# Transposes of gathered rows and activations on VectorE in 32x32 squares, with expert weight rows stored to match, in a one-core decoder layer

## The chip, the cores and the metric

The kernel runs on one core of one Trainium2 chip. The metric is the device time of one execution in microseconds; the time of the kernel before is the median of three runs. Its profile is one more execution. Line numbers L... are those of the kernel before unless the text says otherwise.

## What is computed

One decoder layer on 512 tokens of width 1024: two groups of attention heads, a projection, a LayerNorm, and then a mixture of 32 experts, four per token. The change touches the experts alone:

```
logits = h @ w_router + b_router;  top 4 experts per token, softmax gate weights
for every expert e, with its tokens' rows x (in blocks):
    gt = minimum(x @ w_gate[e] + b_gate[e], 7.0)
    up = clip(x @ w_up[e] + b_up[e], -7.0, 7.0)
    y  = (gt * sigmoid(1.702 * gt) * (up + 1.0)) @ w_down[e] + b_down[e]
x = LayerNorm(alpha * x + (1 + gate2) * sum of weighted y)
```

w_gate, w_up and w_down are 1024 x 1024 in f32, 12.6 MB for each expert and 403 MB for all.

## The kernel before

Attention, projection, first LayerNorm and router take the span up to about 488 us. Then the experts are worked off in **items**. An item is one expert with up to 32 of its tokens; here there are 82 items for 32 experts. `xg` holds an item's gathered rows as 128 x 256: partition 32j + t has quarter j of token t's row. Item m uses one of two weight buffers in `arena`, the even items buffer 0 and the odd items buffer 1, each with 16 rows for gate and up (k = 0 to 7, two each) and 8 for down (q = 0 to 3, two each).

TensorE (`item_body`, L1128) does for item m: gate and up products k = 0 to 3 (`gate_up`, L1065), two 128x128 transposes of the activations of the item before (`activations_transposed`, L1074), k = 4 and 5, the first half of the down products of the item before, k = 6 and 7, two 128x128 transposes of the next item's gathered rows (`rows_transposed`, L1045), the slot products, and the second half of the down products of the item before. Both kinds of transposes go to PSUM and ScalarE copies them to `hTe` and `actT` in SBUF (`rowsT`, L1309; `activationsT`, L1320).

VectorE (`body`, L1797) does for each item the clamps, the gating, and the work for later items: `moved_on`, `slot_values` (which makes the index list of a later gather), `one_hot`, `scatter_indices`, `weighted`. GpSimd issues a gather of rows (`gather`, L660) and a scatter with addition of the weighted results (`scatter`, L676). Ahead of the loop it issues two scatters to nowhere (`nowhere`, L670), the second of which waits for the first to land, and then the first gather.

SyncE issues all weight loads from one queue, in program order. `gate_up_load` (L441) takes 128 consecutive source rows of 4 KB to 128 partitions, 512 KB; `down_load` (L451) takes 256 consecutive rows, 1 MB. Parts of the first two experts are loaded during attention and router; each of the other 30 experts is loaded in a loop (L538) in which every part waits until the last item of the expert that it replaces has used the part (`s_gu`, `s_a`, `s_dn`, `s_c`). In that loop a load also has 12 rows of biases, in two DMAs (`bias_load`, L456).

Of the kernel before, what the change touches and what calls it, by code (L numbers as in the profile page):

```python
# [10 lines left out]
P = 128  # L11
QT = T // P
KC = D // P
# [46 lines left out]
def build_layer(nc, a, out):  # L60
# [4 lines left out]
    with ctx:  # L65
# [154 lines left out]
        hTe = ms[:, 1280:1536].rearrange("p (c t) -> p c t", c=2)  # L220
        actT = ms[:, 1536:1792].rearrange("p (c t) -> p c t", c=2)
# [86 lines left out]
        s_tx, s_xe = sem("rows_transposed"), sem("rowsT_ready")  # L308
        s_a, s_gdr, s_sig, s_urd = sem("gate_up_done"), sem("gate_read"), sem("sigmoid_ready"), sem("up_read")
        s_pr, s_act = sem("gated_ready"), sem("activations_ready")  # L310
        s_tb, s_at, s_c, s_yb = sem("activations_transposed"), sem("activationsT_in_sbuf"), sem("down_done"), sem("y_weighted")
# [43 lines left out]
        def _(sp):  # L355
# [228 lines left out]
        def _(pool):  # L584
# [75 lines left out]
            def gather(ready, free):  # L660

                pool.wait_ge(s_idx, ready)
                if free is not None:
                    pool.wait_ge(s_tx, free)
# [39 lines left out]
        def _(pe):  # L704
# [340 lines left out]
            def rows_transposed():  # L1045

                for c in range(2):
                    last = nc.tensor.transpose(bank[2][:, c * P:(c + 1) * P], xg[:, c * P:(c + 1) * P], ident)  # L1048
                last.then_inc(s_tx, 1)

# [14 lines left out]
            def gate_up(b, k, landed):  # L1065

                pe.wait_ge(s_wg[k], landed)
                for j in range(4):
                    last = nc.tensor.matmul(two(bank[0][strip(j), :]), hTe[:, k % 2, strip(k // 2)],  # L1069
# [3 lines left out]

            def activations_transposed(ready):  # L1074

                pe.wait_ge(s_act, ready)
                for c in range(2):
                    last = nc.tensor.transpose(bank[3][:, c * P:(c + 1) * P], sgm[:, c * P:(c + 1) * P], ident)  # L1078
                last.then_inc(s_tb, 1)
# [6 lines left out]
            def down(b, q, landed):  # L1086

                pe.wait_ge(s_wd[q], landed)
                for c in range(2):
                    for j in range(4):  # L1090
                        last = nc.tensor.matmul(bank[1][strip(j), 0:256], actT[:, c, strip(q)], DN(b, q, c)[:, quarter(j)],  # L1091
# [15 lines left out]
            pe.wait_ge(s_g, 16)  # L1107
            rows_transposed()
# [10 lines left out]
            pe.wait_ge(s_g, 32)  # L1119
            rows_transposed()  # L1120
# [7 lines left out]
            def item_body(m, b):  # L1128
# [9 lines left out]
                for k in (1, 2, 3):  # L1138
                    gate_up(b, k, here)
                activations_transposed(m + 1)  # L1140
                for k in (4, 5):
                    gate_up(b, k, here)
# [3 lines left out]
                pe.wait_ge(s_g, m * 16 + 32)  # L1146
                rows_transposed()
# [9 lines left out]
            activations_transposed(n_items + 1)  # L1157
# [5 lines left out]
        def _(act):  # L1163
# [145 lines left out]
            def rowsT(transposed):  # L1309

                act.wait_ge(s_tx, transposed)
                nc.scalar.activation(hTe.rearrange("p c t -> p (c t)"), bank[2][:, 0:256], ACT.Copy).then_inc(s_xe, 1)

# [6 lines left out]
            def activationsT(transposed):  # L1320

                act.wait_ge(s_tb, transposed)
                nc.scalar.activation(actT.rearrange("p c t -> p (c t)"), bank[3][:, 0:256], ACT.Copy).then_inc(s_at, 1)  # L1323

            act.wait_ge(s_tables, 1)
            rowsT(1)
            n_items = act.value_load(ends_i[0:1, 0:1], min_val=NE, max_val=NX)
            sigmoid(1, 1)
            rowsT(2)
            activationsT(1)  # L1330
            with act.Fori(1, n_items) as m:
# [556 lines left out]
```

## Time and profile before

| | us |
|---|---|
| median of 3 runs | 1762.57 (1762.42 to 1765.37) |
| the profiled execution | 1760.31 |
| its span | 1758.5 |
| TensorE busy in the span | 1503.2 (85%) |
| DMA, mean over the span | 278 GB/s |

A span is the time from the first to the last instruction. "Idle before" or "waited for" names what ended the idle time of an engine. "GB/s" and "DMA share" are those of all 16 DMA engines together.

### The profile page before, as it was taken

The page shows a single profiled execution, that of the slowest core. Times are in us where ns is not written, and L with a number is a line of the kernel's source. Part 1 is how long each engine was busy: PE and PEld are TensorE (multiplying, and loading weights), DVE is VectorE, ACT ScalarE, POOL GpSimd, SP SyncE. Part 2 cuts the span into 40 slices and gives each one's busy share as a digit, 9 for nine tenths or more (in the row PEclk, how much of TensorE's full clock was granted, in tenths as well). Part 3 has the DMA queues.
Part 4 walks back from the last instruction along what each step waited for, and adds up shares of the span by engine and source line. Part 5 has one row for each costly group of instructions (what it writes and reads, how often), then busy time and mean ns, then how long its engine had stood idle before and what let it go on. Part 6 is the DMA issues. An engine that isn't in the chain of part 4 may idle for free. (4 is left out here: it accounts for less than half of the span.)

```text
span 1758.5 us, 39756 instructions
## 1 busy us (share of the span) xinstructions
PE 1503.2 (85%) x14015; PEld 593.0 (34%) x14020; DVE 621.9 (35%) x2319; ACT 250.7 (14%) x690; POOL 294.1 (17%) x220
## 2 busy tenths in 40 slices
PE   7999989889549956878879998998999998989883
PEld 4444445545313311222323332332333332323221
DVE  1147865566823211222222322322233232322224
ACT  1012255630100000000000000000000000000002
POOL 0010001115312210111111221211212111111111
PEclk8999889999679987999999998998999998989887
DMA  9721346741556999999997699769888859295994
GB/s 348 178 85 35 112 163 245 222 171 42 225 201 227 404 404 408 401 405 405 370 406 281 238 346 404 290 233 407 324 301 308 301 216 389 81 405 177 402 405 157
DMA packets 178906, 488.94 MB, mean 278 GB/s; under 512 B 40376, under 2 KB 59892, under 8 KB 177845
## 3 DMA queue, kind: packets, MB, share of 16 engines
q1 hardware_dynamic: 162740, 471.63, 69.6%
q0 software_dynamic: 16128, 16.82, 4.9%
q8 instruction: 22, 0.36, 0.1%
q14 instruction: 16, 0.12, 0.0%
HBM read 474.60 MB, written 17.96 MB: 280 GB/s over the span
## 5 line engine op out<-in xcount | busy, mean ns | idle before, releaser
L1069 PE MATMUL banks<-arena,master 128*32 128x512 f32 x5248 | 674.3, 627 | 147.8 <-DMA arena<-in_w_up 64.7
L1091 PE MATMUL banks<-arena,master 128*32 128x256 f32 x5248 | 339.6, 389 | 2.6 <-DVE master L1780 2.6
L1800 DVE TENSOR_SCALAR master<-banks 128x256 f32<-128x256 f32 x82 | 34.8, 424 | 819.0 <-PE banks L1069 819.0
L1069 PEld LDWEIGHTS banks<-arena,master 128*32 128x32 f32 x5248 | 142.8, 111 | 465.9 <-issue 263.9
L666 POOL DMA_INDIRECT master<-moe_input,misc x84 | 93.8, 1116 | 913.6 <-DVE misc L1768 892.8
L1091 PEld LDWEIGHTS banks<-arena,master 128*32 128x32 f32 x5248 | 156.3, 111 | 141.5 <-issue 59.6
L682 POOL DMA_INDIRECT moe_output<-master,misc x82 | 129.7, 1582 | 101.2 <-issue 97.5
L1323 ACT ACTIVATE master<-banks 128x256 f32<-128x256 f32 x82 | 31.4, 383 | 589.5 <-PE banks L1078 589.5
L831 PE MATMUL banks<-arena 128*128 128x512 f32 x256 | 112.6, 595 | 0.0
L1748 DVE TENSOR_SCALAR master<-cbias 128x128 bf16<-128x128 f32 x340 | 95.0, 343 | 44.5 <-issue 43.9
L1318 ACT ACTIVATE master<-master 128x256 f32<-128x256 f32 x82 | 34.2, 417 | 532.6 <-DVE master L1800 532.6
L1501 DVE CUSTOM_DVE_ANT_0 arena<-banks,master 128x128 f32<-128x128 f32 (+3 forms) x96 | 46.0, 480 | 64.4 <-PE banks L919 63.9
L831 PEld LDWEIGHTS banks<-arena 128*128 128x128 f32 x256 | 47.9, 190 | 60.5 <-issue 59.4
L1272 ACT ACTIVATE arena<-arena,misc 128x128 f32<-128x128 f32 (+3 forms) x96 | 53.1, 554 | 61.7 <-DVE misc L1501 61.7
L991 PE MATMUL banks<-arena 128*128 128x512 f32 x128 | 57.4, 606 | 1.5 <-DVE arena L1595 1.5
L929 PE MATMUL banks<-cst,arena 128*128 128x128 f32 x240 | 41.4, 310 | 13.7 <-ACT arena L1280 11.2
L1048 PE MATMUL banks<-cst,master 128*128 128x128 f32 x166 | 36.6, 303 | 14.4 <-DMA master<-moe_input,misc 14.4
L919 PE MATMUL banks<-arena 64*128 64x128 f32 (+3 forms) x192 | 44.0, 538 | 3.5 <-DVE misc L1501 3.2
L1048 PEld LDWEIGHTS banks<-cst,master 128*128 128x128 f32 x166 | 16.8, 141 | 83.2 <-issue 68.7
L929 PEld LDWEIGHTS banks<-cst,arena 128*128 128x128 f32 x240 | 29.3, 156 | 37.9 <-issue 23.5
L1078 PEld LDWEIGHTS banks<-cst,master 128*128 128x128 f32 x164 | 16.9, 144 | 72.4 <-issue 72.0
L1805 DVE TENSOR_TENSOR master<-master 128x256 f32<-128x256 f32 x82 | 34.9, 425 | 18.1 <-ACT master L1318 18.1
(312 smaller groups left out, 1265.1 us busy)
## 6 DMA issues: line engine op xcount, KB each, us to landing
arena<-in_w_gate SPq DMA_DIRECT2D x256, 512.0 KB, 12.1
arena<-in_w_up SPq DMA_DIRECT2D x256, 512.0 KB, 14.9
arena<-in_w_down SPq DMA_DIRECT2D x128, 1024.0 KB, 14.0
arena<-in_w_ada SPq DMA_DIRECT2D x12, 2048.0 KB, 13.0
arena<-in_x SPq DMA_DIRECT2D x2, 2048.0 KB, 8.5
arena<-in_w_in SPq DMA_DIRECT2D x2, 2048.0 KB, 10.2
master<-bias_by_distance SPq DMA_DIRECT2D x16, 256.0 KB, 4.5
arena<-in_w_in SPq DMA_DIRECT2D x8, 256.0 KB, 4.2
```

The costliest lines, as they stand in the source:

```text
L666: pool.indirect_dma_start(xg, None, h2_d, bass.IndirectOffsetOnAxis(ap=idx_g, axis=0), bounds_check=4 * T - 1, oob_is_err=False).then_inc( ...
L682: pool.indirect_dma_start(acc_d, bass.IndirectOffsetOnAxis(ap=idx_s, axis=0), yb, None, bounds_check=4 * T - 1, oob_is_err=False, compute_ ...
L831: last = nc.tensor.matmul(b[:, :], w_in[:, k, where:where + P], hT[:, k, :], start=(k == 0), stop=(k == KC - 1))
L919: nc.tensor.matmul(bank[(2 * s + half) % 3][:, 0:n], lhs, rhs, start=not masked, stop=True).then_inc(s_S, 1)
L929: last = nc.tensor.transpose(bank[3 + half][:, kb * P:(kb + 1) * P], Sb[:, s % 4, half, kb * P:(kb + 1) * P], ident)
L991: last = nc.tensor.matmul(bank[1 + 2 * (q % 2) + n][:, :], mixT[:, k, q * P:(q + 1) * P], w_out[:, k, n * 512:(n + 1) * 512], start=(k == ...
L1048: last = nc.tensor.transpose(bank[2][:, c * P:(c + 1) * P], xg[:, c * P:(c + 1) * P], ident)
L1069: last = nc.tensor.matmul(two(bank[0][strip(j), :]), hTe[:, k % 2, strip(k // 2)], arena[:, 24 * b + 2 * k:24 * b + 2 * k + 2, quarter(j)] ...
L1091: last = nc.tensor.matmul(bank[1][strip(j), 0:256], actT[:, c, strip(q)], DN(b, q, c)[:, quarter(j)], start=(q == 0 and c == 0), stop=(q = ...
L1272: nc.scalar.activation(Sb[:, s % 4, u % 2, 0:n], Sb[:, s % 4, u % 2, 0:n], ACT.Exp, scale=-1.0, bias=umin[:, u:u + 1], accum_out=usum[:, u ...
L1501: nc.vector.tensor_tensor_reduce(out=Sb[:, s % 4, half, 0:n], in0=bank[u % 3][:, 0:n], in1=biases, scale=1.0, scalar=3e38, op0=ALU.add, op ...
L1748: nc.vector.tensor_scalar(OH[:, q, :].rearrange("p (j t) -> p j t", j=4), iota4, posr[:, q, e], backv, ALU.subtract, ALU.is_equal)
```

## The change

1. The two pairs of transposes leave TensorE, and their copies leave ScalarE. VectorE does each with one instruction over 128 x 256 that transposes every 32x32 square by itself, straight from SBUF to SBUF. In `hTe[:, k, :]` partition 32j + c then holds column 256j + 32k + c of the tokens, and for `actT` likewise with two columns side by side.
2. The weights have to lie in the same order: part k of gate and up now takes rows 256j + 32k + p (j = 0 to 3, p = 0 to 31), and part q of down rows 256j + 64q + 2p + c (c = 0, 1). The source of a gate or up load is now walked as 4 x 32 x 1024 elements, the four runs of 32 rows lying 1 MB apart, and the destination as 128 x 1 x 1024. A down load is walked as 4 x 32 x 2048 at the source (runs of 8 KB) and 128 x 1 x 2048 at the destination. Bytes and number of loads are the same.
3. VectorE transposes the next item's rows first thing after the gate and up products are done, ahead of the clamps, and waits there for the gather. It transposes the activations behind the gating, and waits there for the down products of the item before (`s_c`); its later work is queued behind both.
4. GpSimd issues the first gather ahead of the two scatters to nowhere, and each later one between them.

```diff
-        hTe = ms[:, 1280:1536].rearrange("p (c t) -> p c t", c=2)
-        actT = ms[:, 1536:1792].rearrange("p (c t) -> p c t", c=2)
+        hTe = ms[:, 1280:1536].rearrange("p (k t) -> p k t", k=KC)
+        actT = ms[:, 1536:1792].rearrange("p (q c t) -> p q c t", q=4, c=2)
...
-                src = a["w_up" if m else "w_gate"][0, e, k * P:(k + 1) * P, :]
-                sp.dma_start(dst, src.rearrange("a p n -> p (a n)")).then_inc(s_wg[k], 16)
+                src = a["w_up" if m else "w_gate"][0, e].rearrange("a (j k p) n -> k j p (a n)", j=4, p=GT)[k]
+                sp.dma_start(dst, src).then_inc(s_wg[k], 16)
...
-                sp.dma_start(arena[:, rows2, :], a["w_down"][0, e, 256 * q:256 * q + 256, :].rearrange("a (c p) n -> p (a c) n", p=P)).then_inc(s_wd[q], 16)
+                sp.dma_start(arena[:, rows2, :], a["w_down"][0, e].rearrange("a (j q p c) n -> q j p (a c) n", j=4, q=4, c=2)[q]).then_inc(s_wd[q], 16)
...
-            for n in range(2):
-                nowhere(n)
             gather(1, None)
+            nowhere(0)
             gather(2, 1)
+            nowhere(1)
             gather(3, 2)
...
+            def rows_transposed(landed):
+
+                dve.wait_ge(s_g, landed)
+                nc.vector.transpose(hTe.rearrange("p k t -> p (k t)"), xg).then_inc(s_xe, 1)
+
+            def activations_transposed(ready, free):
+
+                dve.wait_ge(s_act, ready)
+                dve.wait_ge(s_c, free)
+                nc.vector.transpose(actT.rearrange("p q c t -> p (q c t)"),
+                                    sgm.rearrange("p (q t c) -> p q c t", q=4, c=2)).then_inc(s_at, 1)
...
-            def body(m):
+            def body(m, here, landed):
                 dve.wait_ge(s_a, m + 1)
+                rows_transposed(here)
                 dve.wait_ge(s_pr, m + 1)
...
                 nc.vector.tensor_tensor(sgm, sgm, ucl, ALU.mult).then_inc(s_act, 1)
+                activations_transposed(m + 2, m + 1)
                 moved_on(m + 2, m + 2, m * 2 + 4, m + 1)
...
-                dve.wait_ge(s_c, m + 1)
-                scatter_indices(m + 3, m * 16 + 16)
+                scatter_indices(m + 3, landed)
```

TensorE, in the loop, one item. Before (L1078 are the activations' transposes, L1048 the rows', L1091 down, L1069 gate and up):

```order
L1063 MATMUL banks<-misc,cst 32x512 x4
L1069 MATMUL banks<-arena,master 32x512 x12
L1078 MATMUL banks<-cst,master 128x128 x2
L1069 MATMUL banks<-arena,master 32x512 x8
L1097 ISA
L1091 MATMUL banks<-arena,master 32x256 x8
L1084 MATMUL banks<-misc,cst 32x256 x4
L1091 MATMUL banks<-arena,master 32x256 x8
L1069 MATMUL banks<-arena,master 32x512 x8
L1146 ISA
L1048 MATMUL banks<-cst,master 128x128 x2
```

And in the change, with its own line numbers (L1063 gate and up, L1078 down):

```order
L1057 MATMUL banks<-misc,cst 32x512 x4
L1063 MATMUL banks<-arena,master 32x512 x20
L1084 ISA
L1078 MATMUL banks<-arena,master 32x256 x8
L1071 MATMUL banks<-misc,cst 32x256 x4
L1078 MATMUL banks<-arena,master 32x256 x8
L1063 MATMUL banks<-arena,master 32x512 x8
```

The two pairs of transposes are gone, and with them the wait for the gather on TensorE (L1146).

VectorE, start of the work for one item. Before (L1800 and L1802 are the clamps, L1805 and L1808 the gating):

```order
L1800 TENSOR_SCALAR master<-banks 128x256
L1802 TENSOR_SCALAR master<-banks 128x256
L1805 TENSOR_TENSOR master<-master 128x256
L1807 REGISTER_ALU
L1808 TENSOR_TENSOR master<-master 128x256
L1756 COPY misc<-misc 128x6
```

In the change:

```order
L1711 ISA
L1712 STREAM_TRANSPOSE master<-master 128x256
L1778 TENSOR_SCALAR master<-banks 128x256
L1780 TENSOR_SCALAR master<-banks 128x256
L1783 TENSOR_TENSOR master<-master 128x256
L1785 REGISTER_ALU
L1786 TENSOR_TENSOR master<-master 128x256
L1718 STREAM_TRANSPOSE master<-master 128x256
L1732 COPY misc<-misc 128x6
```

One transpose stands ahead of the clamps and one behind the gating.

SyncE, in the load loop, the last gate and up part and the first down part. Before:

```order
L449 DMA arena<-in_w_gate 128x1024
L449 ISA
L449 DMA arena<-in_w_up 128x1024
L559 REGISTER_ALU
L454 ISA
L454 DMA arena<-in_w_down 128x2x1024
```

In the change:

```order
L449 DMA arena<-in_w_gate 128x1x1024
L449 ISA
L449 DMA arena<-in_w_up 128x1x1024
L559 REGISTER_ALU
L454 ISA
L454 DMA arena<-in_w_down 128x1x2048
```

The order of the loads is the same; the form of every weight load is another.

## Rows read from the trace of the kernel before

**Rows 1.** The page: span, TensorE, DMA share in 40 slices, SyncE's queue

```profile
span 1758.5 us, 39756 instructions
...
DMA  9721346741556999999997699769888859295994
...
q1 hardware_dynamic: 162740, 471.63, 69.6%
```

**Rows 2.** Stretches: length, each engine's busy time, PEclk, DMA share, GB/s

```profile
600.00:860.00 260.00, 196.85 (x2044) 63.13 (x2040) 56.71 (x252) 17.07 (x58) 37.87 (x28) 0.90 1.03 404
...
666.04:697.80 31.76, 19.65 (x176) 5.24 (x172) 4.05 (x18) 1.19 (x4) 2.70 (x2) 0.73 1.03 407
...
730.27:762.96 32.69, 25.57 (x268) 8.15 (x260) 8.10 (x36) 2.38 (x8) 5.40 (x4) 0.93 1.03 404
```

**Rows 3.** Who waited for whom, from 650 us: total, times, longest

```profile
PE banks L1069 <- DMA arena<-in_w_up: 59.5, 54, 2.1
...
PE banks L1069 <- DMA misc<-bias_parts: 40.5, 8, 10.2
```

**Rows 4.** Timeline of TensorE in one item: start, length, line, operation, count

```profile
1116.42 0.44 PE L1078 MATMUL banks<-cst,master 128*128 128x128 f32 x2
1116.79 1.92 PE L1069 MATMUL banks<-arena,master 128*32 128x512 f32 x16
...
1122.45 0.44 PE L1048 MATMUL banks<-cst,master 128*128 128x128 f32 x2
1122.72 0.24 PE L1042 MATMUL banks<-cbias,master 128*128 128x6 bf16 x4
```

**Rows 5.** First and last of 30 loads in the loop; first and last of 82 clamps

```profile
544.73 0.38 SPq L449 DMA_DIRECT2D arena<-in_w_gate  x1
...
1675.40 0.36 SPq L449 DMA_DIRECT2D arena<-in_w_gate  x1
...
514.96 0.42 DVE L1800 TENSOR_SCALAR master<-banks 128x256 f32<-128x256 f32 x1 [7.22 <-PE banks L1069]
...
1723.68 0.42 DVE L1800 TENSOR_SCALAR master<-banks 128x256 f32<-128x256 f32 x1 [8.18 <-PE banks L1069]
```

**Rows 6.** Timeline of VectorE: a square transpose in the router, a clamp

```profile
483.92 0.20 DVE L1685 STREAM_TRANSPOSE arena<-arena 32x32 f32<-32x32 f32 x1
...
1109.29 0.42 DVE L1800 TENSOR_SCALAR master<-banks 128x256 f32<-128x256 f32 x1 [7.81 <-PE banks L1069]
```

**Rows 7.** All gathers of GpSimd (its line L666): time from issue to landing

```profile
DMA to landing us min/median/max: 2.2/5.8/6.2
```

**Rows 8.** Timeline ahead of the first item, GpSimd and TensorE

```profile
498.47 1.08 POOL L666 DMA_INDIRECT master<-moe_input,misc  x1 [0.30 <-issue]
504.34 0.69 PE L1048 MATMUL banks<-cst,master 128*128 128x128 f32 x2 [14.39 <-DMA master<-moe_input,misc]
```

**Rows 9.** DMA views of 940 to 992 us (one load) and 9 to 30 us

```profile
q1 hardware_dynamic: 3440, 12.60, 61.6%
...
DMA packets 1269, 8.88 MB, mean 423 GB/s; under 512 B 64, under 2 KB 64, under 8 KB 309
```

**Rows 10.** Timeline of SyncE's issues from attention to the loop, and VectorE at 329 us

```profile
293.68 0.35 SPq L449 DMA_DIRECT2D arena<-in_w_gate  x1
...
315.18 0.81 SPq L357 DMA_DIRECT2D master<-bias_by_distance  x2
329.46 0.29 DVE L1501 CUSTOM_DVE_ANT_0 arena<-banks,master 128x128 f32<-128x128 f32 x1 [0.24 <-DMA master<-bias_by_distance]
...
454.07 0.36 SPq L449 DMA_DIRECT2D arena<-in_w_gate  x1
...
473.53 0.35 SPq L449 DMA_DIRECT2D arena<-in_w_gate  x1
...
487.85 13.19 SPq L454 DMA_DIRECT2D arena<-in_w_down  x8
```

**Rows 11.** Timeline of the tail: the last item's down products begin to be awaited

```profile
1724.00 1.93 PE L1091 MATMUL banks<-arena,master 128*32 128x256 f32 x32
```

More of the change, by code:

```diff
@@ L307, in build_layer @@
         s_g, s_sc = sem("gathered"), sem("scattered")
-        s_tx, s_xe = sem("rows_transposed"), sem("rowsT_ready")
+        s_xe = sem("rows_transposed")
         s_a, s_gdr, s_sig, s_urd = sem("gate_up_done"), sem("gate_read"), sem("sigmoid_ready"), sem("up_read")
         s_pr, s_act = sem("gated_ready"), sem("activations_ready")
-        s_tb, s_at, s_c, s_yb = sem("activations_transposed"), sem("activationsT_in_sbuf"), sem("down_done"), sem("y_weighted")
+        s_at, s_c, s_yb = sem("activations_transposed"), sem("down_done"), sem("y_weighted")
         s_al = [sem(f"moe_output{q}_loaded") for q in range(QT)]
@@ L663, in gather @@
                 if free is not None:
-                    pool.wait_ge(s_tx, free)
+                    pool.wait_ge(s_xe, free)
                 pool.sem_inc(s_past, 1)
@@ L1043, in slots @@
                 last.then_inc(s_rtm, 1)
[L1045 to L1049, printed above, removed]
             def strip(j):
@@ L1068, in gate_up @@
                 for j in range(4):
-                    last = nc.tensor.matmul(two(bank[0][strip(j), :]), hTe[:, k % 2, strip(k // 2)],
+                    last = nc.tensor.matmul(two(bank[0][strip(j), :]), hTe[:, k, :],
                                             arena[:, 24 * b + 2 * k:24 * b + 2 * k + 2, quarter(j)],
@@ L1072, in gate_up @@
                 last.then_inc(s_a if k == KC - 1 else s_gu, 1)
[L1074 to L1079, printed above, removed]
             def down_bias(b):
@@ L1090, in down @@
                     for j in range(4):
-                        last = nc.tensor.matmul(bank[1][strip(j), 0:256], actT[:, c, strip(q)], DN(b, q, c)[:, quarter(j)],
+                        last = nc.tensor.matmul(bank[1][strip(j), 0:256], actT[:, q, c, :], DN(b, q, c)[:, quarter(j)],
                                                 start=(q == 0 and c == 0), stop=(q == 3 and c == 1))
@@ L1137, in item_body @@
                 gate_up_bias(b)
[L1138 to L1141, printed above, removed]
+                for k in range(1, 6):
                     gate_up(b, k, here)
@@ L1318, in sigmoid @@
                 nc.scalar.activation(sgm, gcl, ACT.Sigmoid, scale=1.702).then_inc(s_sig, 1)
-            def activationsT(transposed):
-                act.wait_ge(s_tb, transposed)
-                nc.scalar.activation(actT.rearrange("p c t -> p (c t)"), bank[3][:, 0:256], ACT.Copy).then_inc(s_at, 1)
             act.wait_ge(s_tables, 1)
-            rowsT(1)
             n_items = act.value_load(ends_i[0:1, 0:1], min_val=NE, max_val=NX)
             sigmoid(1, 1)
-            rowsT(2)
-            activationsT(1)
             with act.Fori(1, n_items) as m:
+                act.wait_ge(s_sig, m)
                 nc.scalar.activation(warm, moe_cst[:, M_J:M_J + 1], ACT.Sigmoid)
                 sigmoid(m + 1, m + 1)
-                rowsT(m + 2)
-                activationsT(m + 1)
+            act.wait_ge(s_sig, n_items)
             nc.scalar.activation(warm, moe_cst[:, M_J:M_J + 1], ACT.Sqrt)
@@ L1793, in _ @@
             moved_on(1, 1, 2, 2)
+            rows_transposed(16)
             slot_values(2, 3)
@@ L1812, in body @@
                 one_hot(e)
-                dve.wait_ge(s_c, m + 1)
-                scatter_indices(m + 3, m * 16 + 16)
-            body(0)
+                scatter_indices(m + 3, landed)
+            body(0, 32, 32)
             with dve.Fori(1, n_items) as m:
-                body(m)
+                body(m, m * 16 + 32, m * 16 + 16)
                 weighted(m + 3, m * 16 + 16)
```

10 lines of the change are left out of this document (removed).

## The prediction, made before the changed kernel was run

> **What bounds the kernel now.** I read the page first. TensorE is busy for 85% of the span, but the DMA share stands at 9 in some slices and at 2 to 7 in others [rows 1]: the expert stage has two limits that take turns. The table of stretches shows one of them. From 600 to 860 us the DMA share is 1.03 at 404 GB/s while TensorE works only 197 of 260 us; there the loads set the pace, at one expert in 31.76 us when one item runs beside the load and 32.69 us when two do [rows 2]. The waits agree: TensorE's waits for up weights and for biases that are queued behind weights sum to 100 us [rows 3]. The other limit is TensorE's own row of work: an undisturbed item takes 12.7 or 13.3 us by turns, and the transposes stand in that row [rows 4]. To see which limit holds where, I laid the 82 item starts beside the 30 loads of the loop [rows 5].
>
> **TensorE and VectorE, part by part.** The two pairs of transposes hold TensorE for 0.37 us (1116.42 to 1116.79) and 0.27 us (1122.45 to 1122.72) [rows 4]; with a little less switching between shapes I take 0.74 us an item, 0.6 and 0.85 as bounds. VectorE's new instruction is not in the trace in this size. A square of 32 columns takes 0.20 us, a clamp of 256 columns 0.42 us [rows 6]; I take 0.45 us, bounds 0.4 and 1.6 (eight squares). VectorE transposes the rows right behind the gate and up products, and TensorE comes for them only after slot products and down products, 2.2 to 3 us later, so this is hidden up to about 1.5 us. The activations' transpose waits for the down products of the item before, which end at about that time; the later work of VectorE, with the index list among it, moves back by 0.9 us, and the gather behind it on GpSimd too. The gather is issued 3.6 us behind the first clamp, lands 5.8 us later [rows 7] and has over 3 us left, so this is hidden too.
>
> **First gather.** It was issued at 498.47 us, behind two scatters, and TensorE waited for it until 504.34 [rows 8]. Issued at 491.5, right behind its index list, it frees TensorE some 7.8 us earlier (6 to 8.5).
>
> **The weight loads.** They look like a mere renaming of rows, but their form changes, and this term decides. How many of the 16 DMA engines does a load use? The trace tells by its completion writes. Between 940 and 992 us one expert is loaded: 3440 packets on SyncE's queue [rows 9]. The data are 16 x 128 + 4 x 256 + 2 x 12 = 3096; the rest, 344, is 20 x 16 + 2 x 12. So a load of 128 rows ends with 16 completions and one of 12 rows with 12. The whole run has 162,740 packets on that queue [rows 1]. The code's 820 loads and stores have 149,885 descriptors, which leaves 12,855 completions: 754 x 16 (16, 32, 64 or 128 rows outermost), 65 x 12 (12 rows) and 11 for the single load of 33 rows, exactly. Eleven divides 33, and 16 doesn't. So the engines share out the outermost dimension in equal parts, and their number is the largest up to 16 that divides it.
>
> In the change the outermost dimension of every weight load is 128 at the destination and 4 at the source. No load of the trace has two sides that differ, so the price is bounded by 16 engines (only the destination counts) and 4 (both must be divided). I take 4: the 33-row load shows that the split is by equal shares of whole outermost steps and never by single rows, and a source of 4 outermost steps has no sixteenth part. Nor does a row name the engines; between the same four each time and a set that wanders I take the same, since nothing in a load says where to begin.
>
> The Trainium skill, "DMA: Bandwidth & Descriptors", section "Why a DMA increments its semaphore by 16 and not by 1", states this rule for both sides together, and that SyncE's loads use the lowest-numbered engines. On 12 and 33 rows this trace agrees; on unequal sides and on which engines no run here shows it yet. By that rule the sum is the one below, and against it, were only the destination to count, it is that of the first rival.
>
> On 16 engines the weights of one expert take 31.76 less the 0.93 of one item's gather and scatter (32.69 - 31.76), or 30.8 us. On four they take 4 x 30.8 = 123.2. The down rows now come in runs of 8 KB; the early stretch that is mostly such runs moved 423 GB/s against 404 [rows 2, 9], which on a third of the bytes saves 1.9. The items' own traffic adds 0.93 x 80/30 = 2.5. Sum 123.8 us a load; bounds 115 (a lone engine somewhat faster than in a crowd) and 132.
>
> **Before the loop.** A load of 512 KB takes 5.13 us on four engines, 1 MB 10.3 or a little less. Eight are issued at 293.68 [rows 10] and hold these four until 335. Behind them stand 4 MB of w_out and then the bias table that was issued at 315.18 and that VectorE awaited at 329.46 (0.24 us then) [rows 10]; now it lands near 348, and attention is late by 19 us (10 to 30). The eight loads of 454.07 begin at 473 and end at 514, the rows of the third and fourth token block behind them reach memory by 516, the first gather follows, the six loads of 473.53 end at 547, the eight down loads of 487.85 [rows 10] at 629. Only then can the fourth item begin, whose first product asks for the first load of the loop: 636 us instead of 544.73 [rows 5].
>
> **The loop.** TensorE needs 26 us for two items, a load 124, so every load runs behind the one before unless no item asks for it in time. A load is asked for by the last item r on the slots that it refills, and by the new weights item r + 2 is the first. If the next r is up to three items on, it comes before the load has ended: no gap. That is so for 21 of 29. Four items on (5 times) it comes after TensorE has used the load's last part, about 6.5 us of empty engines (landing 1.8, down products and the next gate product 2.7, issue 2); five (twice) adds an item, 19 us, six (once) 31.5. Together 32.5 + 38 + 31.5 = 102 us. All that the transposes and the gather ahead gain is inside these waits.
>
> **Sum.** 636 + 30 x 123.8 + 102 = 4452 at the end of the last load. From the down products that await it the span had 34.5 us to go (1724.00 to 1758.5) [rows 11, 1]; 1.8 for the landing and 1 for VectorE's transpose behind it, and somewhat less since a few queue sums above count completions four times that come once (20 a load, 0.1 to 0.3 us a load, I take 4 in all): 4452 + 37 - 4 = 4485. The profiled execution lay 1.8 us over its span, the median another 2.3 over that; I keep 4485 as forecast of the median: two and a half times the time before.
>
> **Rivals.**
> (a) Only the destination counts, all 16 engines work, and the change does what it says. Then 0.74 us is gained only in items that TensorE sets. Between a load that is late and the next, I count 36 of 82 items outside the loads' shadow: 26.6 us, and 2 us for single transposes behind a stall. From 545 to 860 us and in six later pairs of loads (the request of the first to the last gate part of the second) the queue keeps its own time, and a faster TensorE only waits longer. The 8 KB runs give 4 to 7 us there, the first gather 7.8. Sum 42: 1721 us (1705 to 1745). For it: the stretch with 423 GB/s read rows that lie 24 KB apart, so distance alone costs nothing [rows 9]. Against: the 33-row load. This one ends faster than before. It decides at the number of engines: with 8 a load would take 63 us and the kernel near 2600, so only 16 is on this side.
> (b) Four engines a load, but another four each time. SyncE issues several loads ahead, so the engines would be nearly full: 1740 us, 1715 to 1820. Nothing in the trace speaks for a turning set.
> (c) VectorE's transposes cost 1.6 us each on all 16 engines' terms: TensorE then waits 0.1 to 1 us an item, and 1721 becomes 1740 to 1790. The 0.20 us square speaks against it; it is part of (a)'s spread.
>
> **Chances.** Four engines, the same ones: 0.86. Rival (a) with (c): 0.11. Rival (b): 0.03. About 0.2% (3.5 us) is what a measurement of this kernel can tell from no change. Slower by more: 0.86 plus 0.01 of (b) and (c), 0.87; within: 0.01; faster: 0.12. The range is for the likeliest case alone, since that holds over 8 in 10: 30 loads by 115 to 132 us are -264 and +246, and the start adds 10 either way; 4230 to 4750.
>
> **What would show it.** In the profile after, the expert stage has a DMA share near 0.26 and about 103 GB/s; a load of the loop starts every 124 us; SyncE's queue has 12 completions fewer for each of 640 weight loads and 512 packets fewer for each expert's down rows, 162,740 - 7,680 - 16,384 = 138,676; TensorE's share falls to about a third, nearly all its waits naming weights; the late bias table shows near 329 us. The square transpose should read 0.45 us and no pair of transposes stand on TensorE. If the DMA share is 1.0 in the expert stage and the stalls last 12 us as before, the split was by the destination and (a) holds. If a load takes about 62 us, eight engines worked. If it takes 124 but the sum is off by 50 or more, my count of the gaps is wrong.

## The result: 4489.9 us against 1762.7

| | before | after |
|---|---|---|
| median, us | 1762.71 | 4489.86 (4489.47 to 4494.82, 4 runs) |
| ratio | 1 | 2.548, 95% interval 2.544 to 2.551 |
| the profiled execution's span, us | 1758.5 | 4488.0 |
| DMA, mean over the span | 278 GB/s | 109 GB/s |

The change makes the kernel two and a half times as slow. The forecast was 4485 us (4230 to 4750). The page of the profile after: the span, TensorE, the DMA share and GB/s in 40 slices, SyncE's queue, and VectorE's two new instructions.

```profile
span 4488.0 us, 38938 instructions
...
PE 1817.2 (40%) x13689; PEld 596.2 (13%) x13690; DVE 682.2 (15%) x2484; ACT 203.4 (5%) x525; POOL 293.6 (7%) x220
...
DMA  7244222222222222222222222222222222222223
GB/s 225 78 158 132 117 100 107 106 106 106 105 107 107 107 107 107 108 106 99 108 100 107 107 100 100 105 108 102 106 108 107 93 106 80 107 107 90 106 107 115
...
q1 hardware_dynamic: 138676, 471.60, 26.8%
...
L1712 DVE STREAM_TRANSPOSE master<-master 128x256 f32<-128x256 f32 x83 | 37.0, 445 | 3075.9 <-PE banks L1063 3057.3
...
L1718 DVE STREAM_TRANSPOSE master<-master 128x256 f32<-128x256 f32 x82 | 36.5, 445 | 385.0 <-PE banks L1078 384.0
```

The reader should see three things. The DMA share stands at 2 through the whole expert stage, where it was up to 9 [rows 1]. The same 471.6 MB go through SyncE's queue, but in 138,676 packets, to the packet the number that four engines for every weight load give. And VectorE's transposes take 0.445 us each, 73.5 us for all 165 in a span of 4488, while TensorE's waits in the expert stage name weights and biases, as the next lines show.

Who waits in the expert stage, from 650 us on (total, times, longest):

```profile
PE banks L1063 <- DMA arena<-in_w_up: 1523.8, 208, 10.3
PE banks L1078 <- DMA arena<-in_w_down: 487.0, 67, 9.5
PE banks L1063 <- DMA misc<-bias_parts: 437.2, 16, 47.4
```

These three lines are 2448 us of waiting for weights and for the biases queued behind them; the two that stood in [rows 3] were 100 us. Steady work, and two of the stretches without loads (length, busy times, granted clock, DMA share, GB/s):

```profile
900.00:1400.00 500.00, 123.69 (x856) 28.50 (x856) 31.61 (x135) 3.72 (x12) 18.88 (x14) 0.55 0.26 107
2117.80:2124.60 6.80, 6.36 (x46) 1.23 (x41) 2.86 (x15) 0.00 (x0) 1.92 (x2) 0.56 0.11 22
...
3782.20:3813.10 30.90, 29.36 (x332) 9.57 (x327) 12.46 (x55) 1.24 (x4) 6.50 (x5) 0.94 0.11 15
```

0.26 of 16 engines is four engines, and 107 GB/s over them is 25.7 GB/s for each: a lone engine is no slower and hardly faster than one in the crowd before (404 GB/s over 16 x 1.03 is 24.5) [rows 2]. SyncE issues ahead: the last down loads of the loop were issued by 4415.1 us, and the last packet of them ended at 4450.0, the work of four engines for over three loads of 1 MB. Had outstanding loads taken different engines, the share would be above a quarter.

### The profile page after: what moved, and what is told of

It is laid out like the page before. It is cut to its first block and busy times, and to the rows that moved or that the text cites. A ratio compares the mean times of both kernels' runs of the same rounds, so it can differ in the third digit from the quotient of the medians.

```text
span 4488.0 us, 38938 instructions
## 1 busy us (share of the span) xinstructions
PE 1817.2 (40%) x13689; PEld 596.2 (13%) x13690; DVE 682.2 (15%) x2484; ACT 203.4 (5%) x525; POOL 293.6 (7%) x220
## 3 DMA queue, kind: packets, MB, share of 16 engines
q1 hardware_dynamic: 138676, 471.60, 26.8%
## 5 line engine op out<-in xcount | busy, mean ns | idle before, releaser
L1063 PE MATMUL banks<-arena,master 128*32 128x512 f32 x5248 | 886.4, 794 | 2012.5 <-DMA arena<-in_w_up 1533.8
L1078 PE MATMUL banks<-arena,master 128*32 128x256 f32 x5248 | 474.1, 504 | 533.1 <-DMA arena<-in_w_down 525.8
L1712 DVE STREAM_TRANSPOSE master<-master 128x256 f32<-128x256 f32 x83 | 37.0, 445 | 3075.9 <-PE banks L1063 3057.3
L1063 PEld LDWEIGHTS banks<-arena,master 128*32 128x32 f32 x5248 | 154.7, 127 | 2553.5 <-DMA arena<-in_w_up 2273.9
L666 POOL DMA_INDIRECT master<-moe_input,misc x84 | 93.2, 1110 | 3636.0 <-DVE misc L1744 3550.3
L1078 PEld LDWEIGHTS banks<-arena,master 128*32 128x32 f32 x5248 | 185.0, 138 | 768.7 <-DMA arena<-in_w_down 548.0
L1718 DVE STREAM_TRANSPOSE master<-master 128x256 f32<-128x256 f32 x82 | 36.5, 445 | 385.0 <-PE banks L1078 384.0
L948 PE MATMUL banks<-arena 128*64 128x128 f32 x480 | 39.9, 299 | 0.2 <-ACT arena L1257 0.2
L1756 DVE SCALAR_TENSOR_TENSOR master<-banks,misc,cst 128x256 f32<-128x256 f32 x82 | 38.9, 474 | 2.1 <-PE banks L1078 2.1
L1057 PE MATMUL banks<-misc,cst 12*32 12x512 bf16 x328 | 37.7, 450 | 0.0
L1783 DVE TENSOR_TENSOR master<-master 128x256 f32<-128x256 f32 x82 | 34.9, 425 | 18.1 <-ACT master L1290 18.1
L1786 DVE TENSOR_TENSOR master<-master 128x256 f32<-128x256 f32 x82 | 34.8, 425 | 2.9
```

Source lines behind the costliest of these rows:

```text
L666: pool.indirect_dma_start(xg, None, h2_d, bass.IndirectOffsetOnAxis(ap=idx_g, axis=0), bounds_check=4 * T - 1, oob_is_err=False).then_inc( ...
L948: last = nc.tensor.matmul(bank[5 + p % 2][half_of(half), q * P:(q + 1) * P], v, PT[:, s % 3, half, kb * P:(kb + 1) * P], start=begins and ...
L1063: last = nc.tensor.matmul(two(bank[0][strip(j), :]), hTe[:, k, :], arena[:, 24 * b + 2 * k:24 * b + 2 * k + 2, quarter(j)], start=(k == 0) ...
L1078: last = nc.tensor.matmul(bank[1][strip(j), 0:256], actT[:, q, c, :], DN(b, q, c)[:, quarter(j)], start=(q == 0 and c == 0), stop=(q == 3 ...
```

## Experiments

Each kernel ran beside the kernel before on the same chip. Most were timed once. Seven times of the kernel before lie within 0.3% and four of the kernel with 16 groups within 1.1%, so among the slow kernels a difference of 1% says nothing. Against the kernel before, the differences are of 16% and more, except for three kernels that were timed in several rounds.

### How many engines: 4, 8 or 16 groups

The first kernel keeps everything of the change but walks the source as 16 groups of 8 rows instead of 4 of 32; the second as 8 groups of 16.

```diff
-  a["w_up" if m else "w_gate"][0, e].rearrange("a (j k p) n -> k j p (a n)", j=4, p=GT)[k]
+  a["w_up" if m else "w_gate"][0, e].rearrange("a (j k p) n -> k j p (a n)", j=16, k=KC)[k]
-  a["w_down"][0, e].rearrange("a (j q p c) n -> q j p (a c) n", j=4, q=4, c=2)[q]
+  a["w_down"][0, e].rearrange("a (j q p c) n -> q j p (a c) n", j=16, q=4, c=2)[q]
```

> The changed kernel, with one thing altered: every weight load walks its source as 16 groups of 8 rows (or of 8 pairs of rows, down) that lie 256 KB apart, where the changed kernel walks 4 groups of 32 that lie 1 MB apart. The groups take other rows of the expert's matrices than the products want, so the output is another; all sizes, transposes, waits and orders are those of the changed kernel. Theory: the number of engines is the largest up to 16 that divides the outermost dimension of both sides; with 16 and 128 that is 16, and the kernel takes the 1721 us of rival (a), 1705 to 1745, with a DMA share of 1.0 in the expert stage. Rival: rows far apart (in runs of 4 and 8 KB) are slow in themselves; then it stays near 4490. Second rival: a source of three dimensions is slow in itself, whatever its outermost one; then it stays near 4490 too.

> The changed kernel with 8 groups of 16 rows at the source, 512 KB apart, in place of 4 groups of 32; the rows taken are again not those that the products want. Theory: 8 engines. The weights of an expert took 122.9 us with about 2.5 of items' traffic in it, so on 8 engines (122.9 - 2.5)/2 + 2.5 = 62.7 us; the first load of the loop near 575 us, 30 x 62.7 = 1881, empty stretches 100 as measured on four engines, tail 39: 2595 us (2520 to 2680), DMA share about 0.5 and 205 GB/s. Rival (the destination alone counts, and distance made the slowness): no halving; by distance about 4490.

Measured: 2186.07 us with 16 groups (ratio 1.241, interval 1.235 to 1.248), 2697.47 us with eight, which is just above the range of its theory. The queue's line on the page of each, 16 groups first:

```profile
q1 hardware_dynamic: 146356, 471.63, 81.4%
```

```profile
q1 hardware_dynamic: 141236, 471.61, 46.7%
```

With 12 (or 4) completion writes more than in the changed kernel for each of the 640 weight loads, the counts are 138,676 + 7,680 = 146,356 and 138,676 + 2,560 = 141,236, as read. So 16, 8 and 4 groups run on 16, 8 and 4 engines, exactly. The kernel with eight moved, in a stretch of loads,

```profile
1020.00:1060.00 40.00, 17.12 (x108) 2.99 (x100) 2.86 (x15) 0.00 (x0) 2.69 (x2) 0.58 0.53 211
```

twice what four did. But with 16 engines the time is 2186 us where all theories that knew only the number of engines said 1721. The engines are busy and slow. Of the three theories on record the first has half of its statement right, and both rivals are refuted as causes of the 4490 us. A second effect is left to find.

### The form alone, with the rows where they were

```diff
-                sp.dma_start(dst, src.rearrange("a p n -> p (a n)")).then_inc(s_wg[k], 16)
+                sp.dma_start(dst, src.rearrange("a (p j) n -> j p (a n)", j=4)).then_inc(s_wg[k], 16)
```

> The kernel before with one thing altered: a gate or up load takes the same 128 consecutive rows, 512 KB, but walks them as 4 groups of 32 rows with every fourth row in a group, so partition 32j + p receives row 4p + j. The products then meet the rows in another order, so the output is another; down loads, the transposes on TensorE and all waits are those of the kernel before. Theory: gate and up loads run on four engines, down loads on 16. An expert then holds the four engines for 2/3 x 120.4 = 80.3 us by gate and up, a quarter of one load each of down's 10.3 us, and 2.5 of items' traffic: 93 us. First load of the loop near 610, 30 x 93 = 2790, empty stretches 100, tail 39: 3540 us (3350 to 3700). Rival (rows 1 MB apart are slow): the rows are as near as before, so 1763 us.

Measured: 3809.12 us. Its queue line and two stretches, gate and up loads in the first, down loads in the second:

```profile
q1 hardware_dynamic: 156596, 471.61, 38.0%
```

```profile
1000.00:1070.00 70.00, 16.61 (x92) 3.60 (x92) 4.05 (x18) 1.19 (x4) 2.71 (x2) 0.52 0.27 106
1080.00:1095.00 15.00, 1.94 (x8) 0.20 (x8) 0.00 (x0) 0.00 (x0) 0.00 (x0) 0.52 1.01 244
```

162,740 - 512 x 12 = 156,596: gate and up loads on four engines, though their rows lie side by side. The same rows in another walk cost two thousand microseconds, so what slowed the change is its form and not how far its rows lie apart. The time is 270 us over the expected one and beyond its range, and the second line shows where part of it lies: the down loads, untouched and on 16 engines, moved 244 GB/s where the kernel before moves 404 [rows 2]. Why they are slow right behind four-engine loads no run here settles.

### Sixteen engines that are slow: distance, walk or share-out

Four kernels vary the distance of the 16 groups: 4 KB (8 KB for down), 64 KB (gate and up only; down loads are plain), 128 KB and 240 KB.

```diff
+  4 KB:   ...[0, e, k * P:(k + 1) * P, :].rearrange("a (p j) n -> j p (a n)", j=16)
+  64 KB:  ...[0, e].rearrange("a (h j k p) n -> h k j p (a n)", h=4, j=16, k=2)[k // 2, k % 2]
+  128 KB: ...[0, e].rearrange("a (h j k p) n -> h k j p (a n)", h=2, j=16, k=4)[k // 4, k % 4]
+  240 KB: ...[0, e, 8 * k:8 * k + 960, :].rearrange("a (j r) n -> j r (a n)", j=16)[:, 0:8]
```

> The changed kernel, its source walked as 16 groups of 8 rows (8 pairs, down), every sixteenth row (pair) of the 128 consecutive rows (pairs) in a group. The rows taken are not those that the products want. The form is that of the kernel with groups 256 KB apart, three dimensions and 16 outermost, whose 4 KB packets took 258 ns (median) and which came out at 2186 us; the 16 groups now begin only 4 KB (8 KB) apart. Theory: the groups' distance of 256 KB made the packets slow, so near rows take 159 to 173 ns again and the kernel 1721 us (1705 to 1745). Rival: the form itself on 16 engines (three dimensions, descriptors of 16 short groups) is slow: 2186 us again.

> The changed kernel with gate and up loads as 16 groups of 8 rows, 64 KB apart (in the kernel before they are 32 KB apart, with 256 KB it took 2186 us), and down loads as 256 consecutive rows in 8 KB runs. The rows are not those that the products want. Theory of distance: if it grows step by step, gate and up packets take between 165 and 200 ns: 1725 to 1850. Theory of a certain large power of two: 1721. Rival (form): gate and up loads slow, down loads not: about 2000.

> The changed kernel with all weight loads as 16 groups 128 KB apart. The rows are not those that the products want. If the slowness grows with distance it lies between the 64 KB and the 256 KB kernel, about 1900; if it needs 256 KB it is 1721 like the natural rows; if the form is slow, 2186.

> The changed kernel with all weight loads as 16 groups 240 KB apart (60 rows), against the 256 KB that gave 2186 us and 258 ns a packet. The rows are not those that the products want, and some are loaded twice in place of others. Theory: the engines disturb each other where their rows lie a power of two apart; 240 KB is none, so packets of 159 to 175 ns and 1721 to 1760 us. Rival: any distance of that size is slow: 2150 to 2200.

Measured: 2191.43, 2051.16, 2192.42 and 2203.34 us, beside 2186.07 at 256 KB. Between 900 and 1100 us they moved, at 4, 128 and 240 KB,

```profile
900.00:1100.00 200.00, 128.77 (x1144) 35.03 (x1136) 38.38 (x160) 4.95 (x16) 21.60 (x16) 0.72 1.03 272
```

```profile
900.00:1100.00 200.00, 130.51 (x1188) 35.55 (x1188) 38.37 (x160) 4.95 (x16) 21.59 (x16) 0.75 1.03 280
```

```profile
900.00:1100.00 200.00, 127.52 (x1152) 35.44 (x1152) 38.37 (x160) 4.95 (x16) 21.61 (x16) 0.73 1.03 276
```

with all engines busy. From 4 to 256 KB the distance plays no part, and the theory of powers of two falls with it. Call a load plain if it takes 128 rows (or pairs of rows) in their order to 128 partitions, with 128 outermost on both sides. The 64 KB kernel shows the effect inside one program, since its down loads are plain: a stretch of down loads, and one of gate and up loads.

```profile
746.00:753.00 7.00, 6.74 (x80) 2.30 (x82) 4.79 (x20) 0.62 (x2) 1.29 (x2) 1.00 1.01 417
772.00:784.00 12.00, 6.39 (x32) 1.20 (x36) 0.00 (x0) 0.00 (x0) 0.00 (x0) 0.50 1.04 252
```

417 GB/s and 252 GB/s, at a DMA share of one in both. What is left is the walk in three dimensions, or the way in which the rows are dealt to the engines. Two kernels tell them apart: the kernel before with gate and up loads in two halves of 64 partitions, and the changed kernel with every load cut into its four pieces of 32 partitions. Both keep two dimensions on both sides; TensorE's and SyncE's waits count the smaller pieces.

```diff
-                sp.dma_start(dst, src.rearrange("a p n -> p (a n)")).then_inc(s_wg[k], 16)
+                for h in (0, 64):
+                    sp.dma_start(dst[h:h + 64], src[:, h:h + 64, :].rearrange("a p n -> p (a n)")).then_inc(s_wg[k], 16)
```

> The kernel before with every gate or up load cut into two loads of 64 partitions (and 64 consecutive rows) each; down loads as before, the whole layer computed, all else the same. Source and destination keep two dimensions, 64 and 64 outermost, which the divisor rule gives 16 engines. Since the kernels with 16 groups were slow at any distance of the groups (4, 64, 128, 240 and 256 KB gave 2191, 2051, 2192, 2203 and 2186 us), distance is out. Two causes are left. Theory W: the walk in three dimensions is slow; then this kernel, with two, is as fast as before, 1762 to 1775 (16 more issues of 0.36 us for an expert fit into SyncE's time). Theory D: only a plain load of 128 rows to 128 partitions is dealt to the 16 engines so that they do not meet at the destination, and any other share-out is not; then gate and up loads run at 200 to 275 GB/s as in the 64 KB kernel, and the time is 2050 to 2270.

```diff
-                sp.dma_start(dst, src).then_inc(s_wg[k], 16)
+                for j in range(4):
+                    sp.dma_start(dst[GT * j:GT * j + GT], src[j]).then_inc(s_wg[k], 16)
```

> The changed kernel with every weight load cut into four, one for each of the four groups of rows that lie 1 MB apart: 32 consecutive rows (32 pairs, down) to 32 partitions each. The rows are those that the products want and the whole layer is computed; source and destination have 32 outermost, so the divisor rule gives 16 engines to each load. The 64-partition loads in two dimensions ran at 274 to 320 GB/s with packets of 204 to 218 ns, in the same kernel whose whole loads of 128 rows ran at 409 GB/s with 164 ns: the walk in three dimensions is not what is slow. Theory D, only whole loads of 128 rows to 128 partitions are dealt so that the 16 engines do not meet: packets over 200 ns, DMA share 1, 12.6 MB at 200 to 300 GB/s, 42 to 63 us an expert: 2000 to 2600. Rival: loads of 32 partitions are dealt well, packets of 159 to 173 ns, and SyncE's 96 issues at 0.36 to 0.6 us set the pace with 37 to 60 us an expert, the DMA share well under 1: 1800 to 2400.

Measured: 2127.95 us with halves, in the range of theory D. The quarters took 2323.62 us, which lies in the ranges of both theories on record for them; the DMA share of 1.04 and the 250 GB/s below decide for slow engines and against the rival's slow issues. The queue lines are 170,932 packets (162,740 + 512 x 16) and 177,076 (138,676 + 640 x 60), so every piece ran on 16 engines. Stretches of the kernel with halves, plain down loads first, then halves; and one of the kernel with quarters:

```profile
q1 hardware_dynamic: 170932, 471.67, 78.5%
```

```profile
755.00:760.00 5.00, 4.73 (x60) 1.39 (x52) 3.22 (x16) 0.09 (x1) 1.23 (x2) 1.00 1.02 408
770.00:788.00 18.00, 11.34 (x58) 1.75 (x54) 1.55 (x8) 0.50 (x2) 2.70 (x2) 0.56 1.04 314
```

```profile
900.00:1100.00 200.00, 134.63 (x1203) 37.23 (x1199) 39.23 (x163) 5.01 (x17) 21.61 (x16) 0.72 1.04 250
```

The walk in three dimensions is ruled out as the one cause: halves and quarters have two and are slow as well. Nor do the more numerous completion writes of smaller loads explain it. In the packet records of the trace of the stretch with halves such a write takes 12 ns (median), while the 4 KB packets themselves take 213 ns, against 164 ns for those of the plain loads in the same kernel. In every kernel here the full rate belongs to loads with 128 rows outermost on both sides, and to no others on 16 engines: 404 to 417 GB/s against 250 (quarters), 252 to 280 (16 groups) and 314 (halves). That this is so is shown, though the plain form alone is no guarantee, as the down loads behind four-engine loads told. The trace of the kernel before held a warning of it. SyncE issues three loads of w_out at 309 us, the first two of them 1 MB each to 64 partitions (L468), and from 312 to 320 us 4 KB packets take 321 ns (median) with all engines busy, at half the full rate. These are large loads, so it is not small ones alone that are slow:

```profile
312.00:320.00 8.00, 6.81 (x63) 4.46 (x64) 5.39 (x22) 6.45 (x16) 0.00 (x0) 1.00 1.02 211
```

That the engines meet where they write, because only the plain load is dealt so that they don't, is argued and not shown: no view names an engine or its partitions. With four and eight engines there is no loss, about 25 GB/s for each, which fits it: fewer engines would meet less often.

The Trainium skill, "DMA: Bandwidth & Descriptors", section "The descriptor swizzle", states that in a transfer to 128 partitions each engine writes partitions of one port, and that the next engines have other ports. The full rate of plain loads fits such a share-out; no run here shows the ports.

### What the rest of the change is worth

Two kernels make one edit each to the kernel before: the first gather ahead of the scatters to nowhere (as in the diff of the change), and down loads in 8 KB runs.

```diff
-  ...[0, e, 256 * q:256 * q + 256, :].rearrange("a (c p) n -> p (a c) n", p=P)
+  ...[0, e, 256 * q:256 * q + 256, :].rearrange("a (p c) n -> p (a c n)", c=2)
```

> The kernel before with the fourth part of the change alone: GpSimd issues the first gather ahead of the two scatters to nowhere, the later ones between them (and VectorE's first index list for a scatter waits for the second scatter to nowhere). The prediction put 7.8 us on it (6 to 8.5) where nothing else is late: 1754 us by that. Rival: TensorE starts its first item 7 us earlier, but the items up to 860 us wait for weight loads, which keep SyncE's own time, so the gain is met there: 1761, no change that can be measured.

> The kernel before with down loads in runs of 8 KB: partition p receives rows 256q + 2p and 256q + 2p + 1 instead of 256q + p and 256q + 128 + p. The products meet the rows in another order, so the output is another; nothing else differs. The prediction put 4 to 7 us on it, from 423 against 404 GB/s on a third of the bytes: 1755 to 1758 us. Rival: the 8 KB packets took 311 to 313 ns where two of 4 KB take 2 x 165, which gives the same 5%, but where TensorE is the slower one nothing is gained: 1760 to 1761.

Measured: the gather 1756.90 us, ratio 0.9955 (0.9939 to 0.9970), by which it is 7.9 us less (5 to 11; the medians alone differ by 6.3). So the gain is real, and its rival is out. The 8 KB runs took 1760.29 us, ratio 0.9979 (0.9969 to 0.9990), 3.7 less (2 to 5.5; medians 2.9), which is nearer to its rival, a gain only where TensorE is not the slower one, than to the forecast. The gather's rows: the index list, the gather, TensorE's first transpose.

```profile
496.00 0.20 DVE L1768 TENSOR_SCALAR misc<-cbias 128x1 f32<-128x1 f32 x1
...
497.31 1.24 POOL L666 DMA_INDIRECT master<-moe_input,misc  x1 [28.54 <-issue]
...
503.81 0.69 PE L1048 MATMUL banks<-cst,master 128*128 128x128 f32 x2 [8.25 <-DMA master<-moe_input,misc]
```

The same list in the kernel before:

```profile
490.38 0.20 DVE L1768 TENSOR_SCALAR misc<-cbias 128x1 f32<-128x1 f32 x1
```

From the end of the list to TensorE's first transpose it was 504.34 - 490.58 = 13.8 us before [rows 8], and is 503.81 - 496.20 = 7.6 now: 6.2 less, within the 6 to 8.5 of the forecast. By the clock of the whole TensorE began a mere 0.5 us earlier, and one could read a missing gain out of that. But in this execution all work ahead of the list already ran 5.6 us later than in the profile of before; its time was also the highest of this kernel's six. Such a step is read from its own start.

### Both wishes met

The last kernel gives VectorE's transposes what they need by columns instead of rows, so that every weight load stays plain. The gathered rows are stored with quarter j of every block of 128 columns side by side, and the gate and up products of group j read columns 256q + 64j to 256q + 64j + 63.

```diff
-                    last = nc.tensor.matmul(two(bank[0][strip(j), :]), hTe[:, k, :],
-                                            arena[:, 24 * b + 2 * k:24 * b + 2 * k + 2, quarter(j)],
+                    last = nc.tensor.matmul(bank[0][strip(j), :].rearrange("p (m q r) -> p m q r", m=2, q=4), hTe[:, k, :],
+                                            arena[:, 24 * b + 2 * k:24 * b + 2 * k + 2, :].rearrange("p m (q j r) -> p m q j r", q=4, j=4)[:, :, :, j],
-                link(nc.vector.tensor_tensor(h2[:, q % 2, :], t, sc2r, ALU.mult))
+                link(nc.vector.tensor_tensor(h2k(q), by_part(t), by_part(sc2r), ALU.mult))
...
-                src = a["w_up" if m else "w_gate"][0, e].rearrange("a (j k p) n -> k j p (a n)", j=4, p=GT)[k]
+                src = a["w_up" if m else "w_gate"][0, e, k * P:(k + 1) * P, :].rearrange("a p n -> p (a n)")
```

> The changed kernel with whole-row-block loads again: gate and up parts are rows 128k to 128k + 127 as in the kernel before, and down part q is rows 256q to 256q + 255 with two consecutive rows for a partition (8 KB runs, source 128 outermost). What VectorE's square transposes need is brought about by columns: the rows that are gathered are stored with their columns in the order quarter j of every block of 128, gate and up products of group j take the columns 256q + 64j to 256q + 64j + 63 for q = 0 to 3 (a strided moving operand), and biases and router weights are loaded to match, in 6 + 7 more small DMAs ahead of the experts. It computes the whole layer. Theory: 16 engines, and so the price of rival (a): 1721 us (1700 to 1745), of which 7.8 is the first gather, 4 to 7 the 8 KB runs, the rest 0.74 us an item on TensorE. Rival: the strided moving operand costs TensorE time (a quarter more in the 512-column products would be 0.3 us x 8 an item): then over 1763. Second rival: the transposes' time on TensorE was not on the path, and the gain is only 12 us: 1750.

Measured: 1724.40 us, ratio 0.9794 (0.9777 to 0.9811), some 36 us less than before and the fastest kernel of this study. Both its rivals, over 1763 and 1750, are out. The starts of three items by TensorE's bias product:

```profile
1098.86 0.40 PE L1069 MATMUL banks<-misc,cst 12*32 12x512 bf16 x4
...
1110.82 0.39 PE L1069 MATMUL banks<-misc,cst 12*32 12x512 bf16 x4
...
1123.35 0.39 PE L1069 MATMUL banks<-misc,cst 12*32 12x512 bf16 x4
```

And in the kernel before:

```profile
1100.10 0.40 PE L1063 MATMUL banks<-misc,cst 12*32 12x512 bf16 x4
...
1113.39 0.39 PE L1063 MATMUL banks<-misc,cst 12*32 12x512 bf16 x4
...
1126.12 0.39 PE L1063 MATMUL banks<-misc,cst 12*32 12x512 bf16 x4
```

24.49 us for two items, against 26.02 before (13.29 + 12.73): 0.76 us an item, where 0.74 was forecast. The strided operand costs TensorE nothing that shows. If the parts add up, which no run shows, the gather and the 8 KB runs are 11.6 of the 36 us (9 by medians), and the other 25 at 0.76 are 33 items, where the prediction counted 36.

## Why the prediction was right, point by point

**Engines by divisors.** Right, to the packet: 138,676 was forecast and read, and the kernels with other divisors followed the same rule in five more counts. The step from a single load of 33 rows to this rule carried the whole forecast.

**One set of four.** Right, by the share of 0.26 with several loads outstanding. Rival (b) is out. The rule that the prediction named from the Trainium skill ("DMA: Bandwidth & Descriptors", section "Why a DMA increments its semaphore by 16 and not by 1") agrees on unequal sides too; that the engines are the lowest-numbered no run here shows.

**A load.** Forecast 123.8 us. The first load of the loop was issued at 657.4 us, and the last packet of the last down part ended at 4450.0, 0.5 us before TensorE went on with it; less 101 us of empty stretches that is (4450.0 - 657.4 - 101.1) / 30 = 123.05. Right, 0.75 us too long.

**The empty stretches.** Forecast five of 6.5 us, two of 19, one of 31.5. Those without a weight packet under way lasted 6.8, 6.2, 6.5, 6.9 and 6.4; 18.2 and 19.2; 31.0. Together 101.1 against 102. This count of which item asks for which load was the most laborious step, and it held in each piece.

**Before the loop.** The mis-sized term. Forecast: the bias table 19 us late (10 to 30), the first load of the loop at 636. Measured: VectorE waited 35.2 us at that place, outside the bounds, and the load was issued at 657.4. SyncE's rows there, and VectorE's:

```profile
296.37 0.68 SPq L449 DMA_DIRECT2D arena<-in_w_gate  x1
297.10 0.60 SPq L449 DMA_DIRECT2D arena<-in_w_up  x1
297.74 0.56 SPq L449 DMA_DIRECT2D arena<-in_w_gate  x1
298.34 3.35 SPq L449 DMA_DIRECT2D arena<-in_w_up  x1
301.73 5.50 SPq L449 DMA_DIRECT2D arena<-in_w_gate  x1
307.27 4.80 SPq L449 DMA_DIRECT2D arena<-in_w_up  x1
...
321.79 16.82 SPq L357 DMA_DIRECT2D arena<-in_w_out  x3
338.66 9.77 SPq L357 DMA_DIRECT2D master<-bias_by_distance  x1
```

```profile
368.64 0.29 DVE L1465 CUSTOM_DVE_ANT_0 arena<-banks,master 128x128 f32<-128x128 f32 x1 [35.23 <-DMA master<-bias_by_distance]
```

The prediction let SyncE issue at its old times and only the transfers be late. But the first three issues take 0.6 us and the later ones 4.8, the time of a load on four engines (5.13 was forecast): with a few loads outstanding SyncE itself is held. So w_out was issued from 321.79 on, and the bias table at 338.66 and not at 315.18 [rows 10]. That is one step that failed: it moved transfers and left the issues where they were. A second stands beside it. The prediction gave w_out and the bias table 13 us behind the eight loads (335 to 348), which is close to the full rate of 16 engines; with all engines busy they moved about half of it.

```profile
328.00:348.00 20.00, 7.17 (x49) 3.51 (x45) 3.06 (x12) 4.04 (x11) 2.30 (x2) 0.68 1.02 198
```

Together they cost 16 of the 21 us by which the first load of the loop came later; how these 16 divide between them no run shows. Some 3 us more were there already when the eight loads were issued, at 296.37 and not at 293.68.

**The sum.** Start +21.4, loads -22.5 (3691.5 for 30 x 123.8 = 3714), empty stretches -0.9, and 38.0 us from the last packet to the end against 37 - 4 = 33: +5.0. Part of the last term is TensorE's clock: from 4450 to 4463 us it was granted 0.54, and its last 48 down products took 4.56 us, where they took 2.80 before. Together 3.0 us over the forecast, 4488.0 for the span. So the 4.9 us between forecast and median are the small difference of errors of up to 23 us. That the sum came closer than its terms is luck; that it lay in the range is not, since no term was off by more than 23 us in a range 520 us wide.

**Transposes and gather.** Right in size: 0.445 us against 0.45, 0.76 us an item against 0.74, for the gather 7.9 us by the ratio and 6.2 by its rows, against 7.8. Too high for the 8 KB runs: 3.7 against 4 to 7, though the interval reaches 5.5. In the changed kernel all of it is hidden inside waits for weights, as forecast.

**Rival (a).** It would have been wrong even with its condition, 16 engines, fulfilled. 16 engines on this form do not give 1721 but about 2186 us, as the groups at 4, 128, 240 and 256 KB showed, and halves and quarters are slow likewise. Its 1721 needs plain loads; with them 1724 was measured. So the sentence that it decides at the number of engines, and that 16 is on the faster side, was wrong: a condition was missing. That distance costs nothing was right. The forecast for eight engines, near 2600, was 4% short of 2697.

## What to carry to other kernels

Before you rearrange a large load, write down the outermost dimension of each side as the instruction carries it: the largest number up to 16 that divides both is the number of engines, and the completion writes in a run's packet count confirm it. Sixteen engines are not enough either: check the GB/s at a DMA share of 1, and keep 128 rows outermost on both sides, since other share-outs gave 250 to 314 GB/s of 404. If another layout is wanted, move it into small tensors or into the columns that the products read, as the last kernel did. When a transfer becomes slow, let it hold the issuing engine too in your sum, and not only the bytes behind it.

## What the runs showed of the hardware beyond that

- A DMA share of 1 says that engines are occupied, not that they are fast: 252 and 417 GB/s both show it.
- SyncE issued the first three of eight loads in 0.6 to 0.7 us each and was held by the fourth already (3.35 us); from the sixth on an issue took as long as a load, 4.8 us.
- The granted clock of TensorE was 0.55 from 900 to 1400 us, where the products wait most of the time, and 0.94 in the empty stretch of 31 us where they ran nearly without a wait (0.5 is 1.2 GHz and 1.0 is 2.4 GHz). Its busy time rose from 1503 to 1817 us with fewer instructions. Most of it lay inside the waits for weights, but not all: in the empty stretch of 6.8 us, where TensorE worked for 6.36 us, the clock was still 0.56.
- The stretch up to the router is the same in the kernel before and in the one with the earlier gather. It began VectorE's first LayerNorm statistics at 417.7 us in the profiled execution of the first and at 423.3 in that of the second. An edit that is worth a few us is not to be read from absolute times behind it.
